# Prompt tiles' expert outputs: one dense pass over the value table instead of row gathers

**Profile.** One profiled execution on the slowest core, in us unless ns is written; L12 is line 12 of the kernel. 1 busy time (PEld: TensorE's weight loads), 2 busy tenths in 40 slices (PEclk: granted clock), 3 DMA queues, 4 the chain that ended last, 5 costly groups with the idle time before them and its releaser, 6 DMA issues.

```text
span 2808.6 us, 19789 instructions
## 1 busy us (share of the span) xinstructions
PE 1603.8 (57%) x6033; PEld 910.3 (32%) x6033; DVE 1950.1 (69%) x2704; ACT 276.1 (10%) x592; POOL 1101.7 (39%) x644
## 2 busy tenths in 40 slices
PE   7996858688999664986676776355495000000000
PEld 3453652223444334755555555111132000000000
DVE  0223187664787565587787778786656999999998
ACT  1021110000121101111121211000110000000000
POOL 0000003222455132133343434123304878888885
PEclk9998988899999777998888888667698555555555
DMA  8776759997999889999999998879989999999997
GB/s 280 254 223 208 256 175 403 414 411 276 353 407 389 304 330 376 320 377 390 393 407 382 408 402 348 279 287 343 376 321 368 422 420 403 422 422 422 422 422 298
DMA packets 263189, 990.94 MB, mean 353 GB/s; under 512 B 31153, under 2 KB 56438, under 8 KB 179272
## 3 DMA queue, kind: packets, MB, share of 16 engines
q0 software_dynamic: 92160, 671.13, 58.8%
q1 hardware_dynamic: 169912, 317.30, 32.4%
q10 hardware_dynamic: 1040, 1.59, 0.2%
HBM read 978.63 MB, written 19.77 MB: 355 GB/s over the span
## 4 chain that ended last, share of the span: by engine, by line
PE 38%; DMA 23%; POOL 16%; DVE 11%; issue 5%; SPq 5%; ACT 1%; DVEq 0%; POOLq 0%; ACTq 0%
POOL arena L1865 16%; PE ps L787 15%; DMA arena<-in_peer_v_dram,arena 8%; DMA arena<-in_cache_nsa_kv_dram 5%; DMA arena<-in_w_in_dram 5%; PE ps L855 4%; PE ps L1014 3%; PE ps L390 3%; DVE arena L1306 3%; PE ps L747 2%; SPq L594 2%; PE ps L393 2%; SPq L595 2%; DMA arena<-in_peer_u_dram,arena 2%; DMA arena<-in_peer_wq_dram 1%
## 5 line engine op out<-in xcount | busy, mean ns | idle before, releaser
L1865 POOL DMA_INDIRECT arena<-in_peer_u_dram,arena x320 | 507.2, 1585 | 1095.1 <-DVE arena L1303 636.0
L1303 DVE CUSTOM_DVE_ANT_0 arena<-arena 128x2048 bf16<-128x2048 f32 x320 | 733.4, 2292 | 186.9 <-DMA arena<-in_peer_u_dram,arena 171.3
L1865 POOL DMA_INDIRECT arena<-in_peer_v_dram,arena x320 | 594.3, 1857 | 581.7 <-DVE arena L1306 201.8
L1306 DVE SCALAR_TENSOR_TENSOR arena<-arena 128x2048 f32<-128x2048 f32 x260 | 611.4, 2351 | 88.7 <-DMA arena<-in_peer_v_dram,arena 52.0
L787 PE MATMUL ps<-arena 128*128 128x512 f32 (+3 forms) x1248 | 554.0, 598 | 62.2 <-DMA arena<-in_w_in_dram 42.5
L787 PEld LDWEIGHTS ps<-arena 128*128 128x128 f32 (+1 forms) x1248 | 210.6, 184 | 376.3 <-issue 352.5
L855 PE MATMUL ps<-arena 128*128 128x512 f32 (+1 forms) x384 | 197.7, 673 | 36.9 <-DMA arena<-in_w_out_dram 36.6
L747 PE MATMUL ps<-arena 128*128 128x512 f32 x288 | 140.4, 639 | 49.5 <-DMA arena<-in_peer_v_dram,arena 47.7
L390 PE MATMUL ps<-arena 128*128 128x128 f32 x512 | 76.0, 323 | 88.7 <-DMA arena<-in_cache_nsa_kv_dram 88.7
L855 PEld LDWEIGHTS ps<-arena 128*128 128x128 f32 (+1 forms) x384 | 74.0, 198 | 147.1 <-issue 145.8
L1014 PEld LDWEIGHTS ps<-arena 128*128 128x128 f32 x1024 | 118.0, 195 | 4.2 <-issue 4.2
(11 more groups left out here) (337 smaller groups left out, 1610.8 us busy)
## 6 DMA issues: line engine op xcount, KB each, us to landing
arena<-in_w_in_dram SPq DMA_DIRECT2D x96, 1024.0 KB, 5.6
arena<-in_w_out_dram SPq DMA_DIRECT2D x48, 1024.0 KB, 7.5
arena<-in_peer_wq_dram SPq DMA_DIRECT2D x48, 1024.0 KB, 6.6
arena<-in_cache_nsa_kv_dram SPq DMA_DIRECT2D x128, 384.0 KB
arena<-in_cache_nsa_kv_dram SPq DMA_DIRECT2D x128, 128.0 KB
arena<-in_state_win_kv_dram SPq DMA_DIRECT2D x32, 256.0 KB, 21.5
out_s_win_dram<-in_state_win_kv_dram SPq DMA_DIRECT2D x1, 8064.0 KB
arena<-in_peer_u_dram,arena POOLq DMA_INDIRECT x320, 10.3
```

The source lines that it names most:

```text
L1303: nc.vector.tensor_tensor_reduce(out=PROD, in0=rows_in, in1=H[t], scale=1.0, scalar=0.0, op0=ALU.mult, op1=ALU.add, accum_out=DOTS[:, c:c ...
L1306: nc.vector.scalar_tensor_tensor(out=ACC[t], in0=rows_in, scalar=GG[:, t, c:c + 1], in1=ACC[t], op0=ALU.mult, op1=ALU.add).then_inc(g_used, 1)
L1865: nc.gpsimd.indirect_dma_start(BUF[SLOT[p]], None, tables[kind], bass.IndirectOffsetOnAxis(EIDX[:, t, c:c + 1].bitcast(U32), 0)).then_inc( ...
```

**Old kernel.**

- time, median of 3 runs: 2811.77 us (2809.36 to 2815.24)
- the profiled execution's own time (its span): 2808.6 us
- PE busy: 1603.8 us, 57%
- DVE busy: 1950.1 us, 69%
- POOL busy: 1101.7 us, 39%
- ACT busy: 276.1 us, 10%
- DMA moved: 990.94 MB, mean 353 GB/s
- of it row gathers: 671.13 MB, 58.8% of the DMA engines' time

**Task.**

```python
def peer_block(x, wq, subkeys, u, v):
    q = (x @ wq).reshape(T, PEER_HEADS, 2, PEER_DKEY // 2)
    s = jnp.einsum('thcd,hcnd->thcn', q, subkeys)
    s1, i1 = lax.top_k(s[:, :, 0], PEER_TOPK)
    s2, i2 = lax.top_k(s[:, :, 1], PEER_TOPK)
    ...
    cidx = (i1[..., :, None] * PEER_NKEYS + i2[..., None, :])
    top, pos = lax.top_k(cand, PEER_TOPK)
    eidx = jnp.take_along_axis(cidx, pos, -1)
    g = jax.nn.softmax(top, -1)
    act = jax.nn.gelu(jnp.einsum('td,thkd->thk', x, u[eidx]))
    return jnp.einsum('thk,thkd->td', g * act, v[eidx])
...
x = x + peer(rmsnorm(x, norm2_g), pwq, psub, pu, pv)
y = rmsnorm(x, final_norm_g)
```

**Patch.** The v rows of the prompt tiles are no longer gathered. All 16384 rows of v are read once, as 128 tiles of 128 x 2048 (the rows i*128+j of one j make a tile), and multiplied on TensorE by a matrix of expert weights, 128 experts x 256 tokens for each j. That matrix is made from products of one-hots: an expert's number is split into i and j; for each token, a matmul of the one-hot of i (128 x 128) with the weighted one-hot of j (128 x 64) gives the weights of 64 values of j. As the matrix of all j does not fit, it is made for j below 64, the dense pass goes over these 64 tiles, and both are repeated for the other half; the one-hots of a half are made in one run of 32 groups of 8 tokens. The row steps on TensorE go. The u gathers of all tiles come in one sequence, the takes between other work are re-spaced (72, not 128, u gathers beside tile 1's projection, 8, not 14, in each sample sequence), and 16 of tile 1's u gathers are left for after tile 2's routing. Gather buffers at the end are 5 instead of 8. Tile 2 still gathers its 64 u and 64 v rows.

```diff
 
-NBUF, NBUF_END = 4, 8
-V_MID = [56, 128]
-PE_GROUPS = (18, 0, 18)
-PE_LATE, NDIAG = 8, 8
-PE_PLAN = (0, 2, 3, 3, 10)
+NBUF, NBUF_END = 4, 5
+NV, NCH, EPH = 4, 32, 64
 EXPERTS = PH * TOPK
 COLS = [EXPERTS, EXPERTS, EXPERTS // 2]
 
 
 def gather_order():
 
-    parts = [["v"] * 36 + ["v", "p"] * 2 + ["p"] * 16,
-             ["v"] * 52 + ["v", "p"] * 2 + ["p"] * (16 - PE_LATE)]
-    assert [len(kinds) + PE_LATE * t for t, kinds in enumerate(parts)] == [V_MID[0], V_MID[1] - V_MID[0]]
-    order, at = [("u", 0, c) for c in range(COLS[0])], 0
-    for t, kinds in enumerate(parts):
-        order += [(kind, 0, at + c) for c, kind in enumerate(kinds)]
-        at += len(kinds)
-        if t == 0:
-            order += [("u", 1, c) for c in range(COLS[1])]
-    end = len(order)
-    order += [o for c in range(PE_LATE) for o in (("p", 0, at + c), ("u", 2, c))]
-    order += [("u", 2, c) for c in range(PE_LATE, COLS[2])]
-    order += [("v", t, c) for t in (1, 2) for c in range(COLS[t])]
-    assert end % NBUF == 0 and at + PE_LATE == COLS[0]
+    order = [("u", t, c) for t in range(TILES) for c in range(COLS[t])]
+    end = COLS[0] + COLS[1]
+    order += [("v", 2, c) for c in range(COLS[2])]
+    assert end % NBUF == 0
     slot = [p % NBUF if p < end else (p - end) % NBUF_END for p in range(len(order))]
     before = [slot[:p].count(b) for p, b in enumerate(slot)]
     last = [max([q for q in range(p) if slot[q] == b], default=None) for p, b in enumerate(slot)]
-    done = [sum((o[0] == "p") == (order[p][0] == "p") for o in order[:p + 1]) for p in range(len(order))]
-    return order, slot, before, last, done
+    return order, slot, before, last
 
 
 def constants():
...
+        JUNK = mem(R_H, D)
+
+        WP = mem3(R_RING, EPH, 2 * P)
+        VT = [mem(n, D) for n in (R_XT, R_Y, R_SKT, R_PAIR)]
+        EXI, EXF = mem3(R_TEMP, 2, 2 * P).bitcast(I32), mem3(R_TEMP + 512, 2, 2 * P)
+        OHA = [mem3(R_TEMP + 1024 * n, 8, P) for n in range(2)]
+        OHB = [mem3(R_TEMP + 2048 + 512 * n, 8, EPH) for n in range(2)]
+        XPO = mem3(R_TEMP + 3072, 3, 2 * P)
+        IOTA = mem(R_TEMP + 3840, P)
...
-            sp.wait_ge(st_c, 16 * 2 * MH)
-            sp.dma_start(ACC[1], x1_rows[0]).then_inc(ld_x1, 16)
-            sp.dma_start(GFB, final_norm_g.rearrange("(a n) -> a n", a=1).to_broadcast([P, D])).then_inc(ld_gf, 16)
-            for t in range(TILES):
-                sp.wait_ge(v_out, t + 1)
+            sp.wait_ge(v_route, 12)
+            sp.dma_start(IOTA, const[:, ncol:ncol + P]).then_inc(ld_const, 16)
+            v_rows = peer_v[0].rearrange("(i j) d -> j i d", j=NKEY)
+            for n in range(NKEY):
+                if n >= NV:
+                    sp.wait_ge(w_used, VW + n - NV + 1)
+                sp.dma_start(VT[n % NV], v_rows[n]).then_inc(w_slot[n % NV], 16)
+                if n == NV - 1:
+                    sp.wait_ge(v_route, 13)
+                    sp.dma_start(ACC[1], x1_rows[0]).then_inc(ld_x1, 16)
+                    sp.dma_start(GFB, final_norm_g.rearrange("(a n) -> a n", a=1).to_broadcast([P, D])).then_inc(ld_gf, 16)
+            for i, t in enumerate(FINAL):
+                sp.wait_ge(v_out, i + 1)
                 out = y_prompt[0, P * t:P * t + P] if t < 2 else y_sample.rearrange("b s d -> (b s) d")
...
-            stepped = [0]
-
-            def row_step(bank=0):
-
-                x = stepped[0]
-                p = ON_PE[x]
-                pe.wait_ge(g_in[SLOT[p]], 16 * BEFORE[p] + 16)
-                pe.wait_ge(a_diag, x + 1)
-                for j in range(4):
-                    last = nc.tensor.matmul(ps[:, bank + j, :], DIAG[:, x % NDIAG], BUF[SLOT[p]][:, j * WC:j * WC + WC],
-                                            start=(x in PE_AT), stop=(x + 1 in PE_AT))
-                last.then_inc(p_used, 1)
-                stepped[0] += 1
 
             for t in range(TILES):
                 r = ROWS[t]
...
-                            if s < PE_PLAN[c]:
-                                row_step()
-                    for x in range(PE_PLAN[4]):
-                        row_step()
...
                                 last = nc.tensor.matmul(ps[:, 4 + c % 2, j * P:j * P + r], RING[:, s, k, j * P:j * P + P], XT[:, KS * s + k, 0:r],
                                                         start=(s == 0 and j == 0 and k == 0), stop=(s == 3 and j == 3 and k == KS - 1))
                         last.then_inc(w_used, 1)
-                        if t and s < PE_PLAN[c]:
-                            row_step()
                     if c:
                         pair_scores(c - 1)
                 pair_scores(3)
-                for x in range(PE_PLAN[4] if t else 0):
-                    row_step()
+
+            pe.wait_ge(a_sc, 12)
+            pe.wait_ge(v_eg, 1)
+            for u in range(2):
+                for n in range(3):
+                    src = GG[:, u, :] if n == 2 else EXF[:, n, P * u:P * u + P]
+                    last = nc.tensor.transpose(ps[:, n // 2, (n % 2) * 256 + P * u:(n % 2) * 256 + P * u + P], src, ident)
+            last.then_inc(t_eg, 1)
+
+            for half in range(2):
+                for n in range(NCH):
+                    pe.wait_ge(v_oh, NCH * half + n + 1)
+                    if n >= 8:
+                        pe.wait_ge(a_w, NCH * half + n - 7)
+                    elif half:
+                        pe.wait_ge(v_flush, n + 1)
+                    for x in range(8):
+                        last = nc.tensor.matmul(ps[:, n % 8, EPH * x:EPH * x + EPH], OHA[n % 2][:, x], OHB[n % 2][:, x], start=True, stop=True)
+                    last.then_inc(t_w, 1)
+                pe.wait_ge(a_w, NCH * half + NCH)
+                for j in range(EPH):
+                    n = EPH * half + j
+                    pe.wait_ge(w_slot[n % NV], 4 * VW + 16 * (n // NV) + 16)
+                    for u in range(2):
+                        for c in range(4):
+                            last = nc.tensor.matmul(ps[:, 4 * u + c, :], WP[:, j, P * u:P * u + P], VT[n % NV][:, c * WC:c * WC + WC],
+                                                    start=(j == 0), stop=(j == EPH - 1))
+                    last.then_inc(w_used, 1)
 
         @block.scalar
         def _(act):
...
-                    if t:
-                        gelu_exp(0)
+                    gelu_exp(0)
...
-                    gelu_exp(1)
...
+
+            def weights_stored(half):
+
+                for n in range(NCH):
+                    act.wait_ge(t_w, NCH * half + n + 1)
+                    nc.scalar.copy(WP[:, :, 8 * n:8 * n + 8].rearrange("p j x -> p x j"), ps[:, n % 8].rearrange("p (x j) -> p x j", x=8)).then_inc(a_w, 1)
+
+            weights_stored(0)
+            weights_stored(1)
             gelu_exp(2)
...
-                    dve.wait_ge(g_used, DONE[p])
+                    dve.wait_ge(g_used, p + 1)
-
-            second = [False]
...
 
                     for i in range(paced_at[0], paced_at[0] + n if t == 1 else 0):
                         dve.wait_ge(w_used, W0[1] + max(i - 2, 0))
-                        take(3 if i % 3 else 2)
+                        take(2 if i < NSLOT * Z_FIRST else 1)
                     paced_at[0] += n
 
...
-                    if t:
-                        gates(0)
...
-                        take(8)
+                        take(4)
...
-                        take(6)
+                        take(4)
...
-
-                    gates(1)
...
-                    if t:
-                        take_halves(t)
+                    if t == 2:
+                        take(1)
...
-                    if t:
-                        take_halves(t + 1)
+                    take(t)
...
-                        take_halves(1 if t == 1 else 3)
+                        take(1)
...
-                        take(2)
+                        take(1)
...
-                        take(5)
+                        take((4, 3)[t - 1])
...
-                        take(10 if c == 0 else 0)
+                        take((12, 4, 4, 4)[c] if t == 1 else (10, 2, 2, 2)[c])
...
+                if t == 1:
+                    take(COLS[0] - taken[0])
...
                         own(nc.vector.tensor_copy(GG[64 * odd:64 * odd + 64, 2, 0:64].rearrange("p (c k) -> p c k", k=TOPK),
                                                   CVAL[r].rearrange("p (c x) k -> p x c k", x=2)[:, odd]))
                     own(nc.vector.memset(X[64:P], 0.0))
-
-            def final_norm(t):
-
+                    dve.sem_inc(v_route, 1)
+
+            take(COLS[0] + COLS[1] - taken[0])
+            gates(1)
+            e = EIDX[:, 0:2, :].rearrange("p t k -> p (t k)")
+            own(nc.vector.tensor_scalar(EXI[:, 0], e, 7, None, ALU.logical_shift_right))
+            own(nc.vector.tensor_scalar(EXI[:, 1], e, NKEY - 1, None, ALU.bitwise_and))
+            nc.vector.tensor_copy(EXF, EXI).then_inc(v_eg, 1)
+            dve.wait_ge(t_eg, 1)
```

(111 more changed lines are left out.)

30 lines of the change are left out of this document (1 added, 29 removed).

**After the run.** Run time went up by 12.5%.

| | before | after |
|---|---|---|
| time, median | 2811.32 us (4 runs) | 3162.45 us (4 runs, 3160.07 to 3164.92) |
| profiled execution's span | 2808.6 us | 3159.6 us |
| PE busy | 1603.8 us, 57% | 2562.3 us, 81% |
| DVE busy | 1950.1 us, 69% | 1595.1 us, 50% |
| DMA moved | 990.94 MB | 857.12 MB |

The change makes the kernel slower: the ratio of the times is 1.1252, 95% interval 1.1236 to 1.1268. The forecast was 3000 us with a range of 2920 to 3080; the direction was right, the time lies 82 us above the range.

A forecast was written before the change was run, and what follows sets the result against it. Row gathers bound the old 680 us tail; TensorE's serial chain would bound the new one. Routing ending at 1880 us plus 1120 behind it (dense 881, one-hots 174, leftover gathers 40, ends 25) gave 3000 us, range 2920 to 3080.

The forecast's parts named there:

- the direction: Whole kernel: slower by over 0.2%, chance 0.93; within 0.2%, chance 0.02; faster by over 0.2%, chance 0.05.
- the middle: Stages before the last routing: give back 250 us as about 120 v gathers leave; routing ends at 1880 us, not 2131.
- The dense product: Behind the last routing: 128 groups of 6.88 us on TensorE, 881 us, with TensorE the limit.
- The 250 us: Before the last routing: tile-1 projection gives back 80 us, the eight sample iterations 100, the rest 70.
- strongest case for a faster kernel: DMA queues and lowered clock bound the middle; it gives back 470 us, total 2780; chance of faster 0.05.
- The one-hot runs: In front of each dense half: VectorE compares, 87 us for 32 groups, twice 174 us.
- 16 leftover u gathers: Behind the last routing: about 40 us by the gathers' pace.
- The ends: Last sums and norms at the kernel's end: an estimated 25 us.

**Why the forecast had the direction right and the time wrong.**

The kernel took 3162 us instead of the 2811 of the kernel before, because the dense pass over the v table puts 1132 us of work in series behind the last routing, where 678 us of gathers had been, while the stages in front (the middle: tile 1's projection and back half, the sample loop, tile 2's back half) gave back only 104 us. The forecast was 3000 us, with 1120 behind the routing and 250 given back in front: of the 162 us that it missed, 148 lie in the middle and 12 behind it.

**The dense product was priced right.** The forecast took four matmuls of 512 columns at 3.44 us from the output projection and came to 881 us for the 1024 such matmuls of the dense pass; the two halves took 442.6 and 442.1 us at a granted clock of 1.00. Transfers did not disturb it: 235 matmul instructions (two to a matmul) fit into 100 us with 156 GB/s beside them (tiles alone) and with 421 (tiles and gathers). That TensorE's product is the limit there is shown by leaving three quarters of it out, which took 266 us off the kernel. The direction was safe because the work behind the routing grew by 454 us, more than the middle could have given back even without a single gather beside it, some 350 us as worked out below.

**The failed step is the middle.** The forecast let the stages in front of the last routing give back 250 us, for some 120 v gathers that go away, and so ended the routing at 1880 us; it ended at 2028. It looked only at what goes away and not at where the change puts the u gathers that remain: the change takes 56 u gathers out of tile 1's projection and 48 out of the sample loop, and sets them into the two back halves, where VectorE's norm and routing stand on the chain. With the u gathers put back where they were, and nothing else changed, the kernel took 3038 us (one execution) and its routing ended at 1905; two more kernels with the u gathers in those places ended it at 1907 and 1920. So the removal of the v work alone was worth 226 us, and the re-spacing took 123 of them back. This is the main cause of the miss.

The same two kernels give the price of a gather by stage: 0.8 us beside tile 1's projection (44 us for 56), 0.4 us in the sample loop (20 for 48), 2.0 and 1.6 us in the back halves (112 for 56, 75 for 48). A u product takes 2.29 us on VectorE, and VectorE also waited for rows to land, 27.9 us in tile 1's back half; how the price divides between the two is not shown. One wait shows a part of it: TensorE stood 75.6 us ahead of the sample loop, until VectorE had finished routing and the u products between its steps, and 36.8 us with the u gathers in their old places.

**The 250 us were put into the wrong stages.** The forecast credited projection and sample loop with 80 and 100 us, from steps such as a wait of 21 us for a cache page, and the rest of the middle with 70. But the kernel before did no v work in those two stages, beyond issuing four v gathers at the end of each. Its v products of full width on VectorE (L1306), by stage in order: tile 1's projection, its back half, the sample loop, tile 2's back half; stretch, us, busy us (count), clock, DMA share, GB/s:

```profile
426.00:909.00 483.00, 0.00 (x0) 0.93 0.96 379
909.00:1231.00 322.00, 70.54 (x30) 0.83 0.90 339
1231.00:1757.00 526.00, 0.00 (x0) 0.84 0.99 389
1757.00:2131.00 374.00, 89.34 (x38) 0.75 0.86 321
```

The products of half width and the row sums on TensorE lie the same way, none in projection and loop. So with the u gathers in their old places these two stages gave back 7 and 1 us, and the back halves 98 and 121. That these add up near the 250 of the forecast is luck. In the changed kernel projection and loop gave 51 and 21, because u gathers left them. Without any gather beside them they took 411 and 471 us instead of the 483 and 526 of the kernel before, at DMA shares of 0.39 and 0.47: 72 and 55 us are all that taking gathers away could bring. The projection is then TensorE's (403 of 411 us busy). A sample sequence of 66 us is still 58 us long without gathers, though its chain then holds no page transfer. A long wait for a transfer in the chain of one kernel is not free time: take it away, and the chain goes on over the matmuls and what lies between them.

The forecast's strongest case for a faster kernel, a middle bound by the DMA queues, needed 470 us from it. Without a gather, the projection, the sample loop and tile 2's back half give 72, 55 and 127 us, 254 together, and tile 1's back half, 322 us before and 224 with four gathers left in it, gives some 100 more: about 350, so that case was out of reach.

**The one-hot runs were mis-sized.** The forecast made them VectorE's, 174 us together; they took 222 (110.6 and 111.2 up to the first dense matmul). It priced only VectorE's compares and products and put the matmuls at nothing, as hidden behind them; it had also read that a busy TensorE kept the clock at 1.00. At the granted clock of 0.50 that these runs had, with TensorE busy throughout, a group's matmuls took 3.42 us, more than the 2.46 us in which VectorE makes a group. When each of these matmuls streamed 128 columns instead of 64, the clock read 0.95 over the run, the matmuls of a group took 2.05 us, and the runs took 81 and 82 us.

**Two small terms, and a misreading.** The forecast had 16 leftover u gathers behind the routing, 40 us, and the description of the change said that they are left and that a sample sequence has 8. A take of 2 in that loop is unchanged, so a sequence has 10 (and had 16 before, not 14), and nothing is left over; from the end of the routing to the first one-hot matmul it took 10 us. The ends took 16 us, not 25. These two, 39 us too much, cancel most of the 48 that the one-hots added, so the sum behind the routing, 1120 us forecast and 1132 measured, is nearer than its terms by luck.

**Why a cheaper product would not have saved the design as it stands.** The kernel before had 256 gathers of 1 MB behind its last routing. The changed one has 128 dense tiles and 128 gathers there: again 256 transfers of 1 MB. With only a quarter of the dense matmuls the kernel still took 2897 us; its dense stretches ran at 408 to 415 GB/s, near the 405 at which the gathers alone had run. The Trainium skill, page "Trainium Kernel Development and Optimization", section Key Constraints, says that transfers issued from several engines run on the same 16 DMA engines and interleave. This trace agrees: tiles issued by SyncE beside gathers issued by GpSimd moved 421 GB/s in the fullest stretch of 100 us, and gathers alone 422. The dense pass saves bytes only in the middle, where the v gathers of tile 0 had been. With the product in bf16 (other rounding) the kernel took 2775 us, and with the u gathers back in their old places as well 2671 us, 5% faster than the kernel before. In f32 the old places and the faster one-hot runs together gave 2985 us.

**What to carry to other kernels.**

When work leaves a stage, look up what the change puts into its place: price each moved item by the stage it goes to, by who is on the chain there (here 0.4 us for a gather beside the sample loop, 2.0 us in a back half), look up in which stage the work that goes away really ran, and count every unchanged call beside the changed ones. Before crediting a stage with a transfer's wait, ask how long the stage is with that traffic wholly gone; one run with the work moved away answers it. For a dense pass that replaces gathers, compare bytes at the same place in the program, and TensorE's time at the data type used, before anything else.

**What the runs showed of the hardware that was not expected.**

In the one-hot runs the profile shows TensorE as busy for 100.00 of 100 us at a granted clock of 0.50. The second of these runs stands right behind a dense half at 1.00 and still read 0.51. The same number of matmuls with twice the columns had a clock of 0.95 and finished a group in 2.05 us instead of 3.42, so there doing more per matmul took less time; why the clock differs is not shown. The Trainium skill, page "Trainium Kernel Development and Optimization", section Performance Expectations, calls matmul busy time a bad metric for how close a kernel is to roofline. This trace agrees: by the times of a group, what filled those 100 us takes 60 at the higher clock. The weight loads read 100.00 busy there too, so they did not tell either.

A lighter issue of transfers came back in part as landing time: with the page look-ups left out, 16 page transfers were issued in 11.2 us instead of 18.6, and the last one landed 21.2 us after its issue instead of 17.5 (over seven sequences 20.4 to 22.9 instead of 16.6 to 17.6).
